# Gate columns in the output gate's product, both attentions' values in one, projections reordered, some transposes later

**Profile.** The page is one execution under the profiler, slowest core; times in us unless marked ns, Lnnn a source line. Parts: engine busy times, 40 slices in busy tenths (PEclk is TensorE's granted clock), DMA queues, the critical chain, the costliest instruction groups (busy, mean ns, idle before and its releaser), DMA issues.

```text
span 1661.1 us, 26484 instructions; the slowest of 8 cores (1648.0 to 1661.1 us)
## 1 busy us (share of the span) xinstructions
PE 1505.5 (91%) x9307; PEld 757.3 (46%) x9480; DVE 591.7 (36%) x1186; ACT 588.6 (35%) x1077; POOL 211.4 (13%) x345
## 2 busy tenths in 40 slices
PE   4799999997786999999999999999767789999996
PEld 1344444555543444444444444445444344444443
DVE  4331211546746542121131211134775454311113
ACT  3341111847644342111151111165775442411114
POOL 1100000313440010000100000021244001000000
PEclk9799999998989999999999999999998999999998
DMA  9989617309644489972396863530303358841033
GB/s 188 186 144 150 105 18 127 61 27 156 114 76 83 92 144 167 168 127 53 62 168 110 138 121 60 79 73 13 81 10 57 72 96 135 151 78 36 1 52 102
DMA packets 31499, 161.05 MB, mean 97 GB/s; under 512 B 3947, under 2 KB 7659, under 8 KB 17548
## 3 DMA queue, kind: packets, MB, share of 16 engines
q0 software_dynamic: 23664, 141.71, 50.8%
q1 hardware_dynamic: 7708, 17.65, 3.2%
HBM read 289.49 MB, written 9.45 MB: 180 GB/s over the span
## 4 chain that ended last, share of the span: by engine, by line
PE 79%; DMA 6%; DVE 6%; issue 4%; ACT 3%; POOL 1%; DVEq 0%; ACTq 0%; POOLq 0%; SPq 0%
PE ps L71 79%; DMA sb_slot<-w_ada 3%; DVE sb_arena L80 2%; ACT sb_arena L77 1%; DVE sb_arena L90 1%; DMA sb_xT<-xT 1%; DMA o_C<-sb_arena 1%; POOL sb_arena L80 1%; PE ps L74 1%; DVE sb_Clo L80 1%; DMA sb_arena<-w_gu 1%; ACT sb_hT L77 0%; ACT sb_rstd L77 0%; DVE sb_arena L96 0%; ACT sb_sqb L77 0%
## 5 line engine op out<-in xcount | busy, mean ns | idle before, releaser
L71 PE MATMUL ps<-sb_hT,sb_slot 128*128 128x512 bf16 x2313 | 534.0, 387 | 8.8 <-ACT sb_hT L77 4.0
L77 ACT ACTIVATE sb_arena<-ps 128x512 bf16<-128x512 f32 (+6 forms) x556 | 287.4, 545 | 593.3 <-PE ps L71 576.2
L71 PE MATMUL ps<-sb_arena 128*128 128x512 bf16 (+5 forms) x2316 | 372.5, 302 | 47.5 <-ACT sb_arena L77 18.7
L71 PEld LDWEIGHTS ps<-sb_hT,sb_slot 128*128 128x128 bf16 x2368 | 231.7, 99 | 288.8 <-issue 42.2
L80 DVE TENSOR_TENSOR sb_arena<-sb_arena,ps 128x512 bf16<-128x512 f32 (+1 forms) x208 | 126.0, 606 | 486.2 <-PE ps L71 470.2
L71 PEld LDWEIGHTS ps<-sb_arena 128*128 128x128 bf16 (+1 forms) x2380 | 192.0, 102 | 223.9 <-issue 78.1
L71 PE MATMUL ps<-sb_hT,sb_arena 128*128 128x512 bf16 x1123 | 252.3, 382 | 6.6 <-DMA sb_arena<-w_gu 5.0
L77 ACT ACTIVATE sb_sqb<-sb_xT 128x512 bf16<-128x512 f32 x112 | 68.8, 625 | 313.4 <-DVE sb_xT L90 306.4
L71 PEld LDWEIGHTS ps<-sb_hT,sb_arena 128*128 128x128 bf16 x1152 | 112.4, 98 | 140.9 <-issue 10.4
L90 DVE SCALAR_TENSOR_TENSOR sb_xT<-ps,sb_Gcoef,sb_xT 128x512 f32<-128x512 f32 x96 | 72.1, 751 | 278.5 <-PE ps L71 275.7
L71 PE MATMUL ps<-sb_arena,sb_slot 128*128 128x512 bf16 x637 | 146.8, 379 | 4.7 <-DVE sb_arena L80 3.8
(11 more groups left out here) (108 smaller groups left out, 879.9 us busy)
## 6 DMA issues: line engine op xcount, KB each, us to landing
sb_slot<-w_ada POOLq DMA_DIRECT2D x26, 1024.0 KB, 11.8
sb_slot<-w_gu POOLq DMA_DIRECT2D x26, 1024.0 KB, 16.9
sb_arena<-w_gu POOLq DMA_DIRECT2D x18, 1024.0 KB, 22.1
sb_arena<-w_down POOLq DMA_DIRECT2D x23, 704.0 KB, 7.4
sb_arena<-w_ada POOLq DMA_DIRECT2D x10, 1024.0 KB, 13.9
sb_slot<-w_in POOLq DMA_DIRECT2D x10, 1024.0 KB, 18.2
sb_slot<-w_down POOLq DMA_DIRECT2D x9, 704.0 KB, 8.7
sb_slot<-dftF POOLq DMA_DIRECT2D x6, 1024.0 KB, 17.1
```

The source lines that it names most:

```text
L71: return BLANK if self.e is None else self.e.matmul(out, lhsT=lhsT, rhs=rhs, start=start, stop=stop)
L77: return BLANK if self.e is None else self.e.activation(out=out, in_=in_, func=func, bias=bias, scale=scale)
```

**Old kernel.**

| | before |
|---|---|
| time, median of 3 | 1661.35 us (1658.56 to 1710.26) |
| profiled execution, its own time | 1662.2 us |
| span of its slowest core | 1661.1 us (cores 1648.0 to 1661.1) |
| PE busy | 1505.5 us (91%) |
| DVE, ACT, POOL busy | 591.7, 588.6, 211.4 us (36%, 35%, 13%) |
| mean granted TensorE clock, by core | 0.960 to 0.967 of full speed |
| chain of waits that ended last | PE 79%, DMA 6%, DVE 6%, issue 4%, ACT 3%, POOL 1% |

**Computes.**

```python
def mix_context(h, p):
    b = h.shape[0]
    aq, ak, av, ao, ai, af, bq, bk, bv, cq, ck, cv, du = split_in(h @ p['w_in'])
    ...
    ya, st_f, st_b = mlstm_bidir(aq, ak, av, ao, ai, af, zero, zero, p)
    kB = rmsnorm(_heads(bk, KV_B), p['g_knorm'])
    vB = _heads(bv, KV_B)
    yb = attend_blocks(rmsnorm(_heads(bq, H_B), p['g_qnorm']), kB, vB, None)
    kC = _heads(ck, KV_C)
    vC = _heads(cv, KV_C)
    yc = attend_blocks(_heads(cq, H_C), kC, vC, _sink(p['sinks']))
    yd = hyena_mixer(du, p)
    y = jnp.concatenate([ya, yb, yc, yd], -1) @ p['w_out']
```

**Patch.** The gates' 16 columns join the output gate's 256 in one product of 272, whose bank is read by ScalarE (sigmoid) and then by VectorE (gates). Both attentions' values are one product of 256 columns, made ahead of the first attention; VectorE copies the second attention's half to a side buffer and GpSimd copies it to its place later; the two key products take their weights from one load. The order of the projections changes: queries of the mLSTM first, then the output gates, keys, and the token products; the second half's output gates come as a block before the forget gates' logarithm. The mLSTM transposes `mt` come some steps later each, the last three among the second attention's preparation, and the Hyena transposes `ht` two turns later. Weight packing, two output buffers and their stores change to match; the total of weight bytes stays.

```diff
@@ -687,6 +688,7 @@
         for k in range(8):
+            self.pe_h(self.layer, 1, c, k)
...
@@ -732,21 +734,19 @@
             out = [("pre", g, p), ("pre", g, p + 1), ("rot", g, p), ("pre", g, p + 2), ("rot", g, p + 1)]
-            return out + [("v", g, c * 4), ("v", g, c * 4 + 1), ("rot", g, p + 2), ("v", g, c * 4 + 2), ("v", g, c * 4 + 3)]
+            if g:
+                return out + [("rot", g, p + 2)]
+            return out + [("v", c * 4, 0), ("v", c * 4 + 1, 0), ("rot", g, p + 2), ("v", c * 4 + 2, 0), ("v", c * 4 + 3, 0)]
         U = self.units()
-        out = [("gt", 0, 0), ("q", 0, 0), ("tail", 0, 0), ("q", 1, 0), ("h", 0, 2), ("k", 0, 0), ("h", 2, 4), ("k", 1, 0), ("h", 4, 6)]
-        for t in range(4):
-            out += [("kv", t, 0), ("og", t, 0)]
-            if t == 0:
-                out.append(("h", 6, 8))
-        out += prep(0, 0)
-        gates = [("gt", 1, 0), ("q", 0, 1), ("gl", 0, 0), ("q", 1, 1), ("k", 0, 1), ("k", 1, 1), ("kv", 4, 0), ("cum", 0, 0), ("kv", 5, 0), ("kv", 6, 0), ("kv", 7, 0)]
-        gates += [("gx", 0, 0)] + [("og", t, 0) for t in (4, 5, 6, 7)]
+        out = [("q", 0, 0), ("q", 1, 0), ("tail", 0, 0), ("og", 0, 0), ("og", 1, 0), ("h", 0, 2), ("og", 2, 0), ("h", 2, 4), ("og", 3, 0), ("h", 4, 6)]
+        out += [("k", 0, 0), ("h", 6, 8), ("k", 1, 0)] + [("kv", t, 0) for t in range(4)] + prep(0, 0)
+        out += [("og", t, 0) for t in (4, 5, 6, 7)]
+        gates = [("gl", 0, 0), ("q", 0, 1), ("q", 1, 1), ("cum", 0, 0), ("k", 0, 1), ("k", 1, 1), ("kv", 4, 0), ("gx", 0, 0), ("kv", 5, 0), ("kv", 6, 0), ("kv", 7, 0)]
             out.append(x)
-            if i and i % 3 and second:
+            if i and second:
...
@@ -758,6 +758,8 @@
                 fill.append([("mr", i - 1, 0)])
+            if i >= 6:
+                fill.append([("mt", i - 2, 0)])
...
@@ -773,11 +775,9 @@
                 fill.append([("ms", i, 0)])
-            if i >= 5:
-                fill.append([("mt", i - 1, 0)])
-        fill += [[("mr", 7, 0)], [("my", 7, 0)], [("mt", 7, 0)]]
-        fill += [[x] for x in prep(1, 0) + prep(1, 1)]
-        hy = [("hu", 0, 1), ("hu", 0, 2), ("hu", 1, 1), ("hz", 0, 0), ("hu", 1, 2), ("hu", 0, 0), ("hz", 1, 0), ("hu", 1, 0), ("ht", 0, 0), ("ht", 1, 0)]
+        late = [[x] for x in prep(1, 0) + prep(1, 1)]
+        fill += [[("mt", 6, 0)]] + late[0:2] + [[("mr", 7, 0)]] + late[2:3] + [[("my", 7, 0)]] + late[3:6] + [[("mt", 7, 0)]] + late[6:]
+        hy = [("hu", 0, 1), ("hu", 0, 2), ("hu", 1, 1), ("hz", 0, 0), ("hu", 1, 2), ("hu", 0, 0), ("hz", 1, 0), ("hu", 1, 0), None, None, ("ht", 0, 0), ("ht", 1, 0)]
...
@@ -797,8 +797,10 @@
             elif n >= 80 and n % 2 and hy:
-                out.append(hy.pop(0))
-        return out + [("ty", 1, 1)] + hy + [("hG", 0, 0), ("hG", 0, 1), ("hG", 1, 0), ("hG", 1, 1)]
+                x = hy.pop(0)
+                if x:
+                    out.append(x)
+        return out + [("ty", 1, 1)] + [x for x in hy if x] + [("hG", 0, 0), ("hG", 0, 1), ("hG", 1, 0), ("hG", 1, 1)]
...
@@ -839,27 +841,21 @@
-            elif kind == "gt":
-                wg = self.weights(("G", l), 16)
-                pb = B["gt", l, x] = take(("dve_gts", (l, x)))
-                for t in range(4):
-                    y = self.pe_tok(pb, t * 16, x * 4 + t, wg, 0, 16)
-                y.then_inc(*self.done("pe_gt", (l, x)))
             elif kind == "og":
-                pb = B["og", l, x] = take(("act_sgo", (l, x)))
-                self.pe_tok(pb, 0, x, self.weights(("A1", l)), 256, 256).then_inc(*self.done("pe_og", (l, x)))
+                pb = B["og", l, x] = take(("act_sgo", (l, x)), ("dve_gts", (l, x)))
+                self.pe_tok(pb, 0, x, self.weights(("OG", l), 272), 0, 272).then_inc(*self.done("pe_og", (l, x)))
...
@@ -937,10 +933,11 @@
             elif kind == "pre":
-                w, (ti, c) = self.weights(("attn", l, x)), self.PREP[i]
-                n = x * 6 + i
+                ti, c = self.PREP[i]
+                w, n = self.weights(("attn", l, 1 if ti == "k" else x)), x * 6 + i
                 pb = B["pre", l, n] = take(("act_qsq" if x == 0 else "act_raw", (l, n)))
-                self.pe_feat(pb, c, w, 256 if ti == "k" else ti * 128).then_inc(*self.done("pe_pre", (l, n)))
+                self.pe_feat(pb, c, w, 256 + x * 128 if ti == "k" else ti * 128).then_inc(*self.done("pe_pre", (l, n)))
...
@@ -951,12 +948,11 @@
             elif kind == "v":
-                w = self.weights(("attn", l, x))
-                pb = B["v", l, x, i] = take(("act_vo", (l, x, i)), ("dve_vp", (l, x, i)))
-                self.pe_tok(pb, 0, i, w, 384, 128).then_inc(*self.done("pe_v", (l, x, i)))
+                i = x
+                pb = B["v", l, i] = take(("act_vo", (l, i)), ("dve_vp", (l, i)))
+                self.pe_tok(pb, 0, i, self.weights(("attn", l, 0)), 256, 256).then_inc(*self.done("pe_v", (l, i)))
...
@@ -978,7 +974,7 @@
                 PE.wait_ge(*self.upto("act_p", (l, x)))
-                self.after(PE, ("dve_vp", (l, g, 7)), ("pool_a0", (l, g)))
+                self.after(PE, ("pool_v1", l) if g else ("dve_vp", (l, 7)), ("pool_a0", (l, g)))
...
@@ -1060,7 +1056,7 @@
             elif kind == "gl":
-                ACT.wait_ge(*self.upto("dve_gts", (l, 1)))
+                ACT.wait_ge(*self.upto("dve_gts", (l, 7)))
...
@@ -1118,6 +1114,8 @@
                     self.after(ACT, ("pe_rot", (l, n - 3)), ("pool_t1", (l, n - 3)))
+                elif n == 0:
+                    ACT.wait_ge(*self.upto("act_h", (l * 3 + 1) * 16 + 15))
...
@@ -1144,10 +1142,9 @@
             elif kind == "v":
-                if x and i == 0:
-                    self.after(ACT, ("dve_hm", (l, 7)), ("sp_out_C0", (l, 3)), ("sp_out_C1", (l, 0)))
-                ACT.wait_ge(*self.upto("pe_v", (l, x, i)))
-                ACT.act(a["vout%d" % x][:, i, :], B["v", l, x, i][:, 0:128], AF.Copy).then_inc(*self.done("act_vo", (l, x, i)))
+                i = x
+                ACT.wait_ge(*self.upto("pe_v", (l, i)))
+                ACT.act(a["vout"][:, i, :], B["v", l, i][:, 0:256], AF.Copy).then_inc(*self.done("act_vo", (l, i)))
...
@@ -1324,7 +1318,7 @@
-                    self.after(DVE, ("sp_out_k", (l, 0)), ("sp_out_v", (l, 0)), ("act_kf", (l, 0, 1)))
+                    DVE.wait_ge(*self.upto("sp_out_v", l))
...
@@ -1356,6 +1350,8 @@
             elif kind == "mt":
+                if x == 4:
+                    self.after(DVE, ("sp_out_k", (l, 0)), ("act_kf", (l, 0, 1)))
...
@@ -1390,8 +1386,11 @@
             elif kind == "v":
-                DVE.wait_ge(*self.upto("act_vo", (l, x, i)))
-                DVE.cp(a["v%d" % x][:, 2 + i, :, 0:64], B["v", l, x, i][:, 0:128].rearrange("p (a b) -> p a b", a=2)).then_inc(*self.done("dve_vp", (l, x, i)))
+                i = x
+                DVE.wait_ge(*self.upto("act_vo", (l, i)))
+                v = B["v", l, i][:, 0:256].rearrange("p (g a b) -> p g a b", g=2, a=2)
+                DVE.cp(a["v0"][:, 2 + i, :, 0:64], v[:, 0, :, :])
+                DVE.cp(a["v1s"][:, i, :, :], v[:, 1, :, :]).then_inc(*self.done("dve_vp", (l, i)))
...
@@ -1462,11 +1461,11 @@
-        self.load(("G", l), d["w_inG"][l], (2,))
-        self.load(("A1", l), d["w_in"][l, 0], (0,))
-        self.load(("A2", l), d["w_in"][l, 1], (1,))
-        self.load(("attn", l, 0), d["w_in"][l, 2], (3,))
-        self.load(("attn", l, 1), d["w_in"][l, 3], (4,))
+        self.load(("Q", l), d["w_inQ"][l], (2,))
+        self.load(("OG", l), d["w_inO"][l], (0,))
+        self.load(("KV", l), d["w_in"][l, 0], (1,))
+        self.load(("attn", l, 1), d["w_in"][l, 2], (4,))
+        self.load(("attn", l, 0), d["w_in"][l, 1], (3,))
...
@@ -1475,6 +1474,9 @@
             POOL.memset(v[:, 2:10, :, 64:65], 1.0).then_inc(*self.done("pool_a0", (l, g)))
+            if g:
+                POOL.wait_ge(*self.upto("dve_vp", (l, 7)))
+                POOL.cp(v[:, 2:10, :, 0:64], a["v1s"]).then_inc(*self.done("pool_v1", l))
```

More of the change, by code:

```diff
@@ L235, in declare @@
         for nm, shp in (("w1_gu", [NL, 11, 128, 4096]), ("w1_down", [NL, 8, 128, 2816]), ("w2_gu", [NL, 11, 128, 4096]),
-                        ("w2_down", [NL, 8, 128, 2816]), ("w_in", [NL, 5, 128, 4096]), ("w_inG", [NL, 128, 128]),
+                        ("w2_down", [NL, 8, 128, 2816]), ("w_in", [NL, 4, 128, 4096]), ("w_inO", [NL, 128, 2176]),
+                        ("w_inQ", [NL, 128, 2048]),
                         ("w_inD", [NL, 128, 2048]), ("w_out", [NL, 2, 128, 4096])):
@@ L241, in declare @@
             d[nm] = inp(nm, shp)
-        for nm, shp in (("yT", [D, T]), ("o_gk", [NL, 128, T]), ("o_gv", [NL, 128, T]), ("o_sk", [NL, 128, T]),
-                        ("o_sv", [NL, 128, T]), ("o_C", [NL, 2, 4, 128, 2, 65]), ("o_m", [NL, 2, 4, 4])):
+        for nm, shp in (("yT", [D, T]), ("o_gk", [NL, 128, T]), ("o_sk", [NL, 128, T]), ("o_v", [NL, 128, 2 * T]), ("o_C", [NL, 2, 4, 128, 2, 65]), ("o_m", [NL, 2, 4, 4])):
             d[nm] = outp(nm, shp)
@@ L323, in declare @@
```

(79 more changed lines are left out.)

**Forecast.** TensorE was taken to set the pace, so only its busy and idle time counted: 5 + 2 (idle before gate products) + 1 + 10 + 4 = 22 us saved, less 4 us new waits, 1661 - 18 = 1643 us, range 1626 to 1658.

**After the run.** The kernel now needs 1.1% less time.

| | before | after |
|---|---|---|
| time, median of 5 | 1658.56 us | 1640.74 us |
| ratio after to before | | 0.9885, 95% interval 0.9855 to 0.9915 |
| profiled span, slowest core | 1661.1 us | 1640.7 us (cores 1630.7 to 1640.7) |
| mean granted TensorE clock, by core | 0.960 to 0.967 | 0.966 to 0.974 |

What follows compares the result with a forecast made beforehand.

Steps and rivals of the forecast that it cites:

- largest term: TensorE's wait for GpSimd's mLSTM result before the transposes, 16.3 us: 10 us of it taken as gone.
- The narrow gate products: Gates' 16-column products in both layers: 6.0 us removed, about 1 us given back by wider output gates, 5 us saved.
- The joined values: Attentions' values as 128 instructions of 256 columns instead of 256 of 128: 18.5 us to about 17.7, 1 us saved.
- The mLSTM transposes: Other work now stands before each transpose, filling TensorE's 16.3 us wait for GpSimd: 10 us gone.
- The Hyena transposes: TensorE's wait for VectorE's line 90 before Hyena's transposes, 2.0 us at 537.40, is filled: 4 us in both layers.
- Four us of new waits: Output gate's bank comes free only after ScalarE, then VectorE; later second-half norm delays its inputs: 4 us lost.
- The slower outcome: TensorE waits for second-half inputs, Hyena's chain passes the attention: some 15 us per layer, 1669 us; over 2% slower 0.03.

**Why the time was forecast right and its largest term was not.**

The forecast was 1643 us, 18 us less than before; measured were 1640.7 us and, on a second chip, 1641.2 to 1645.8 us, ratios of 0.9885 and 0.9905. Time and direction were right. The reason given for them was only partly so: the forecast counted busy time and idle time; its largest term, 10 us, came to nothing, and what it left out, the granted clock, made over a third of the gain.

The main cause of the measured outcome: both mixers together took 569.9 us before and 554.5 us after in the mean of the cores, in each of two profiles. Of these 15.4 us TensorE stood idle 6 to 7 us less (90.7 and 92.0 for 98.1 us), lost 6 to 7 us less to a lowered clock while it worked (32.0 and 30.6 for 37.7 us), and had 2 us less work (431.8 and 431.9 for 434.1 us). Two parts of the change were shown to carry it; the following figures are medians of the cores. With the whole projection part put back, the projections took 77.6 and 80.4 us in the two layers instead of 75.5 and 75.0, 7.5 us more, and both mixers 558.7 us for 552.5 and 555.3, 3 to 6 us more. With both groups of transposes put back, both mixers took 559.1 us, 4 to 7 us more, and 4.3 us of it in one place, the Hyena stage of layer 2.

Point by point:

- The narrow gate products were priced at 5 us net, 47 ns for each of 128 less the widened gates. Where they stood the price holds: from first start to the next product the four blocks took 5.7 us, less 0.9 us for the wider gates, 4.8 us. It holds because three of the blocks stood behind a wait, where the first eight matmuls started 126 ns apart or more. Put back alone behind each output gate, without a wait, 32 of them lengthened four gates from 3.87 to 4.45 us: 18 ns each net, 2.3 us in all. The Trainium skill ("TensorE: Matmul & The Clock Gate", Part 1) has starts of small matmuls never closer than about 25 ns; the trace agrees, since 18 ns plus the 7 ns that 16 columns cost on a wide one (16/256 of 109 ns) makes 25 ns.
- The joined values were priced at 1 us. Apart they cost 16.3 us of TensorE, joined 15.9 us: 0.4 us.
- The mLSTM transposes were to give 10 of the 16 us of waiting for GpSimd. This step failed. The wait did fall, from 16.3 to 9.5 us over the span, but the idle time of the mLSTM and attention stages did not: 48.6 us before, 48.1 and 49.4 us after. With the transposes put back alone the mixers took 555.5 us, no more than the changed kernel's 555.3 us. In one stage, 5.7 us less for GpSimd stood beside 6.5 us more for VectorE's steps in the same mLSTM recurrence. This reads as a chain at whose next point TensorE must wait as well.
- The Hyena transposes were to give 4 us, 2.0 us of wait per layer. The sum is near, the reading was not. Of the 15.4 us before such transposes 9.2 us belong to the attention and 2.0 us to Hyena in layer 1; the wait in layer 2 was 4.2 us, and behind it the granted clock was 0.63 and then 0.80 for 12 us, which cost a further 2.9 us. All of the gain lies in layer 2: its Hyena stage fell from 95.5 to 90.7 us, by 1.9 us of idle time and 2.8 us of clock, and was 95.0 us with both groups of transposes put back. In layer 1 the stage took 90.5 us before and 91.0 us after: the wait of 2.0 us went, but the one before the last transposes grew from 1.3 to 2.4 us and the clock loss from 1.6 to 3.1 us. The Trainium skill (same page and part) calls the throttled state the default and says that "activity releases the throttle"; the trace agrees, with 1.00 before the wait of 4.2 us, 0.63 and 0.80 in the 12 us behind it, 1.00 in the 6 us after those, and 1.00 throughout where the wait was 0.85 us.
- Four us of new waits were set against the gain, from the output gate's bank being read by two engines in turn. Waits of 1.6 us for ScalarE did appear in each layer's projections; with the first half's order alone put back the projections' idle time was 3.3 us lower, so the size was near. But idle time there fell altogether, from 6.3 to 4.6 us and from 7.0 to 4.2 us. One wait that went was in the forecast's own rows and in none of its terms: 6.0 us before the output gates' products, for VectorE, are 0.0 us after, and 2.7 us with the whole projection part put back. Only the 4.0 us before the narrow products were looked at, and 2 us of them counted.
- The slower outcome, with the second half's inputs late and the transform's chain pushed behind the attention, was not seen: with the first half's order alone put back the time was the same (550.8 us for both mixers), and layer 1's Hyena stage grew by 0.5 us.

So a term of 10 us that came to nothing was made good by some 6 us of clock and by waits in the projections of which the forecast had left out the largest. That the sum came out is in part luck.

Open: the narrow blocks and the joined values took 5.2 us less of TensorE, but the work in both mixers fell by 2 us only; where the other 3 us came back is not traced. The two parts put back make up 7 to 13 of the 15 to 18 us. The kernel that kept later transposes and joined values but had the old projection part was 11.7 us faster in both mixers than the kernel before, of which the transposes explain a third to a half. The rest points to the second attention's values, made ahead of the first attention instead of during it: in that kernel the projections' idle time was 10.7 us for 13.7 us, although some 7 us of products had moved in. No run put them back, and why their move should help is not shown. In the clock's gain only the 2.9 us of layer 2's Hyena stage are tied to one wait; for layer 2's projections (core 5) a loss of 5.1 us with the old part and 3.6 us with the new one is shown, not which step lowers the clock.

**What to carry to other kernels.**

A wait that a step moves past is gained only if the next consumer of the same chain isn't waiting for it too: before pricing it, look for what TensorE asks of that recurrence next. Price a wait of several microseconds on TensorE with the clock behind it, read from the granted clock of the stretches after it; here a wait of 4.2 us was followed by 2.9 us lost to the clock, and filling it gave 1.9 us of idle time and 2.8 us of clock. Count lowered clock only where matmuls run, or idle time is counted twice. Price narrow matmuls by where they stand: 25 ns each among others, 126 ns for the first ones behind a wait. And price every wait that stands beside the products you move; here the one left out was the largest, 6.0 us.

**What the runs showed of the hardware.**

Joining two products of 128 columns into one of 256 gains almost nothing at full clock (16.3 us to 15.9 us for 256 and 128 matmuls, each with its own weight load), while 16 columns of their own cost 25 ns. Behind a wait of 1.1 to 1.3 us the first eight such narrow matmuls, each with its own weight load, started 126 ns apart or more, and the rest 25 ns apart. The granted clock differs between two layers that run the same instructions: the Hyena stage before lost 1.6 us to it in layer 1 and 6.2 us in layer 2, and the second layer's stage was 5 us longer for it and for one wait. Behind the waits of 4.2 and 4.6 us in layer 2's stage the granted clock fell to 0.5 on all eight cores, behind the wait of 2.0 us in layer 1's on three of the eight.
